# Turning x with a diagonal of inverse roots, and one split of the attention stage in another place

## The chip, the cores and the metric

The kernel runs on one core of one Trainium2 chip. The metric is the device time of one execution in microseconds (us). TensorE (PE) multiplies into PSUM banks, VectorE (DVE) and ScalarE (ACT) work on SBUF and PSUM, GpSimd (POOL) issues a few DMAs and clears a few tiles, SyncE (SP) issues the DMAs of the weights. Each engine runs its own instructions in the order in which they are written, and the engines wait for each other on semaphores.

## What is computed

Two transformer blocks, one after the other, over 256 tokens of width 1024, each of two layers, all in fp32. The reference, cut to the parts that matter here:

```python
def rms_norm(x, g):
    x32 = x.astype(jnp.float32)
    y = x32 * lax.rsqrt(jnp.mean(x32 * x32, axis=-1, keepdims=True) + RMS_EPS)
    return (y * g.astype(jnp.float32)).astype(x.dtype)

def modulate_pre(x, g_pre, shift, scale):
    return rms_norm(x, g_pre) * (1.0 + scale[:, None, :]) + shift[:, None, :]

# first block, each layer: feed-forward, mixer, feed-forward, each behind such a norm
h = modulate_pre(x, g[0, 0], mod[:, 0, 0], mod[:, 0, 1])
y = swiglu_ffn(h, ffn_w_in[layer, 0], ffn_w_out[layer, 0])
x = gated_post_add(x, y, g[0, 1], mod[:, 0, 2], 0.5)
# second block, each layer: the same three behind a norm with a gain alone
h = h + HALF * _swiglu(_rmsnorm(h, ffn1_norm[l]), ffn1_w_in[l], ffn1_w_out[l])
# mixer of the first block's second layer: attention of 16 heads with compressed, selected and
# window branches; with 256 tokens all four blocks of 64 are selected
o = g_cmp * o_cmp + g_sel * o_sel + g_win * o_win
```

## The kernel before

The residual stream x lies with tokens on the partitions, as four pieces of 128 tokens x 512 columns: `piece(x, 2 * t + o)` is token half t, column half o. The matmuls of a stage want it turned: features on the partitions, eight chunks j of 128 features x 256 tokens. Each weight half (128 x 1024) comes by DMA into a ring of three tiles, ACT rounds it into `w_hi` (`hi`, L1417), DVE makes the rest `w_lo` (`lo`, L2058), and PE makes three one-pass products of it: hi by hi, hi by lo, lo by hi. The function `advance(to)` on either engine issues these splits up to a half, so a call of it fixes at which place among the engine's other work a split stands.

A planner (`make_plan`) lists the stages. The turn of x occurs twelve times: in the opening (`open_turn`, L635; `open_norm`, L1475), in five norms with modulation (two for layer 0, one for the keys and values, two for layer 1), and in six norms of the second block with a gain alone. A norm goes like this. ACT squares the four pieces with a sum; DVE adds the sums and takes the reciprocal (`inverse`, L2184); ACT takes the root (`root`, L1451) into `rs[:, t]`, and then scales the pieces 0 and 1 of token half 0 into `xs` (L1472); DVE scales the two pieces of token half 1 (`second_scaled`, L2192). PE in `turn` (L619) first makes products of constants that nobody reads (`keep_clock`: 18 of them behind a `post` stage, 10 behind a `half` or `resid` stage, and in the norm in front of the attention the products of `compress` instead), then 16 transposes of 128 x 128 (L630) in the order column half, token half, chunk. The transpose of a chunk's second token half counts `turned`. In `parts_of_h` (L1518) ACT waits for a chunk, applies gain and shift out of PSUM and rounds it, and DVE makes the low part (L2212, L2231). The first weight tile of the stage (`first_tile`, L673) then takes chunk after chunk, six products for each.

The attention stage `nsa` has 16 steps s, a step being one pair of heads for one half of the queries; odd steps have twice as many keys as even ones. In the steps ACT does this (L1677): `high(s - 1)` takes the output of the step before, `copy(s)` takes the turned probabilities for the values product, `exps(s + 2)` makes four exponentials (256 keys where s is odd, 128 where it is even), and then comes one split of the output weights: behind steps 0, 1 and behind each even step from 2 to 14. DVE does in a step `low(s - 1)`, which waits for `high(s - 1)`, then `scaled(s + 1)`, in odd steps `second_copy(s)`, then `biased(s + 2)`, for whose scores it waits, and in even steps the low part of a split. PE does `turned_(s, 0)`, `scores(s + 2)`, in odd steps `turned_(s, 1)`, which waits for `copy(s)`, then `spread_half(s - 1)`, which waits for `low(s - 1)`, and `values(s)`.

Of the kernel before, what the change touches and what calls it, by code (L numbers as in the profile page):

```python
# [14 lines left out]
P = 128  # L15
# [29 lines left out]
ALU = mybir.AluOpType  # L45
# [291 lines left out]
def build(nc, consts_d, vecs_d, c_d, x_d, last_d, cmp_d, lora_d, weights_d, row_d, out_d):  # L337
    with ExitStack() as ctx:
# [117 lines left out]

        xs = carve(23296 - 2048, 4, 512)

# [135 lines left out]
        def _(pe):  # L594
# [24 lines left out]
            def turn(st):  # L619

                if st.mod == (1, 1):
                    compress()
                else:
                    keep_clock(SPARE, KEEP_BEFORE.get(st.x_from, 0))
                pe.wait_ge(front_taken, st.front) if st.front else None
                for o in range(2):
                    for t in range(2):
                        pe.wait_ge(x_scaled[t], 2 * st.turn + o + 1)
                        for j in range(4 * o, 4 * o + 4):
                            ins = nc.tensor.transpose(chunk(st, j)[:, t * P:(t + 1) * P],  # L630
                                                      xs[:, 2 * t + o, j % 4 * P:(j % 4 + 1) * P], K("ident"))
                            if t == 1:
                                ins.then_inc(turned, 1)

            def open_turn(st):  # L635

                pe.wait_ge(consts_landed, 16)
                for o in range(2):
                    for t in range(2):
                        pe.wait_ge(x_scaled[t], o + 1)  # L640
                        for j in range(4 * o, 4 * o + 4):
                            ins = nc.tensor.transpose(half(j // 2, j % 2)[:, t * P:(t + 1) * P],
                                                      xs[:, 2 * t + o, j % 4 * P:(j % 4 + 1) * P], K("ident"))
                            if t == 1:
                                ins.then_inc(turned, 1)
# [765 lines left out]
        def _(act):  # L1411
# [49 lines left out]
            def norm(st):  # L1461
# [6 lines left out]
                for t in range(2):  # L1468
                    root(st, t)
                    if t == 0:  # L1470
                        act.wait_ge(root_ready, 2 * st.norm + 1)
                    fn(xs[:, t, :], piece(x, t), ACT.Identity, scale=rs[:, 0:1]).then_inc(x_scaled[0], 1)  # L1472
                parts_of_h(st)

            def open_norm(st):  # L1475
# [4 lines left out]
                for t in range(2):  # L1480
                    root(st, t)
                for t in range(2):
                    act.wait_ge(root_ready, t + 1)
                    for o in range(2):
                        fn(xs[:, 2 * t + o, :], piece(x, 2 * t + o), ACT.Identity, scale=rs[:, t:t + 1]).then_inc(x_scaled[t], 1)
                for b in range(4):
# [151 lines left out]
            def nsa(st):  # L1638
# [38 lines left out]
                for s in range(16):  # L1677
                    if s:
                        high(s - 1)
                    copy(s)  # L1680
                    if s < 14:
                        exps(s + 2)
                    if s == 14:
                        root_table()
                    if s < 2:
                        advance(st.half + 11 + s)
                    elif s % 2 == 0:
                        advance(st.half + 12 + s // 2)
                high(15)
# [361 lines left out]
        def _(dve):  # L2051
# [139 lines left out]

            def second_scaled(st):  # L2192

                dve.wait_ge(root_ready, 2 * st.norm + 2)
                for o in range(2):
                    ts_(xs[:, 2 + o, :], piece(x, 2 + o), rs[:, 1:2], None, ALU.mult).then_inc(x_scaled[1], 1)

            def norm(st):
# [4 lines left out]
                inverse(st, 1)  # L2203
                second_scaled(st)
                lo_part(st.half + 1, 1)
# [997 lines left out]
```

## Time and profile before

| | us |
|---|---|
| median of 3 runs | 2425.17 |
| lowest and highest | 2424.66, 2427.56 |
| the profiled execution | 2423.72 |
| its span (first to last instruction) | 2421.9 |
| PE busy in it | 2316.7 (96%) |
| mean granted clock of PE | 0.991 of 2.4 GHz |

The profiled execution has its own time, 2423.72 us, of which 1.8 us lie outside the span. Below, a line of the timeline gives the start in us from the span's start, the duration in us of the merged instructions, the engine, the line of the kernel, the operation, what it writes and reads, the shape and the count; in brackets the idle time of the engine before it and what ended it. All calls of ACT have the line of one helper (L1413), and most products of PE the line of another (L601), so instructions are known by their tiles. An fp32 product of PE stands in the trace as two records.

### The profile page before, as it was taken

The numbers are of one execution on the slowest core, as the hardware profiler recorded it, in microseconds if no ns is written. First come the engines' busy times: TensorE is split into PE (matmuls) and PEld (weight loads), VectorE is DVE, ScalarE is ACT, GpSimd is POOL, SyncE is SP. The second block draws the span as 40 slices with busy tenths as digits, with TensorE's granted clock in tenths as the row PEclk, the third lists the DMA queues.
The fourth block names the chain that finished last, engine by engine and source line by source line (L and its number), as shares of the span: only waits on it lengthen the run. The fifth ranks groups of instructions, "written<-read, shape, count | busy, mean of one in ns | idle before, by whom it ended". The sixth has DMA issues, their size and how long they took to land.

```text
span 2421.9 us, 44959 instructions
## 1 busy us (share of the span) xinstructions
PE 2316.7 (96%) x16696; PEld 2056.8 (85%) x16696; DVE 1751.8 (72%) x2806; ACT 1278.8 (53%) x1953; POOL 12.2 (1%) x28
## 2 busy tenths in 40 slices
PE   7999899999999889999999999999999999999998
PEld 7888878888888768888889898888888888988887
DVE  6888888888988767766667675666676675757666
ACT  5445454454445556446446573654454475536444
POOL 0000000000000000000000000000000000000000
PEclk9999999999999999999999999999999999999999
DMA  8886978867997315754555441455555543405553
GB/s 328 276 297 229 322 271 288 296 209 283 323 312 273 114 53 172 239 197 157 190 190 175 133 145 48 157 187 187 190 174 190 190 163 125 148 23 174 198 190 124
DMA packets 130437, 480.66 MB, mean 198 GB/s; under 512 B 14608, under 2 KB 14784, under 8 KB 129776
## 3 DMA queue, kind: packets, MB, share of 16 engines
q1 hardware_dynamic: 128448, 467.62, 57.1%
q0 software_dynamic: 1840, 10.93, 1.2%
q8 instruction: 110, 1.80, 0.3%
q14 instruction: 39, 0.32, 0.0%
HBM read 477.41 MB, written 1.07 MB: 198 GB/s over the span
## 4 chain that ended last, share of the span: by engine, by line
PE 76%; DVE 9%; ACT 8%; issue 5%; DMA 2%; SPq 0%; DVEq 0%; ACTq 0%
PE bank L601 74%; ACT work L1413 3%; ACT w_hi L1413 2%; DVE w_lo L2062 2%; DMA ring<-weights 2%; ACT sq L1413 1%; DVE y L2096 1%; PE bank L630 1%; ACT L1413 1%; ACT h_split L1413 1%; PE bank L1227 0%; DVE work L2486 0%; DVE y L2618 0%; DVE work L2413 0%; DVE y L2254 0%
## 5 line engine op out<-in xcount | busy, mean ns | idle before, releaser
L601 PE MATMUL bank<-h_split,w_hi 128*128 128x256 f32 (+1 forms) x5344 | 1157.5, 337 | 30.1 <-DVE w_lo L2062 12.7
L2062 DVE TENSOR_TENSOR w_lo<-ring,w_hi 128x1024 fp32r<-128x1024 f32 x715 | 871.3, 1222 | 371.6 <-ACT w_hi L1413 370.5
L1413 ACT ACTIVATE w_hi<-ring 128x1024 fp32r<-128x1024 f32 x726 | 765.4, 1057 | 630.9 <-PE bank L601 539.9
L601 PEld LDWEIGHTS bank<-h_split,w_hi 128*128 128x128 f32 x5344 | 906.9, 192 | 124.2 <-issue 21.4
L601 PE MATMUL bank<-h_split,w_lo 128*128 128x256 f32 x3896 | 756.8, 284 | 0.1
L601 PEld LDWEIGHTS bank<-h_split,w_lo 128*128 128x128 f32 x3896 | 616.5, 192 | 24.3 <-DVE w_lo L2062 0.5
L1413 ACT ACTIVATE work<-bank 128x512 f32<-128x512 f32 (+1 forms) x266 | 154.8, 586 | 330.3 <-PE bank L601 300.7
L601 PE MATMUL bank<-w_hi,act_hi 128*128 128x512 f32 x704 | 275.5, 391 | 0.2
L601 PE MATMUL bank<-w_lo,act_hi 128*128 128x512 f32 x704 | 274.9, 391 | 0.0
L601 PE MATMUL bank<-w_hi,act_lo 128*128 128x512 f32 x704 | 274.0, 389 | 0.0
L2096 DVE CUSTOM_DVE_ANT_0 y<-ring,v_first 128x1024 f32<-128x1024 f32 x160 | 189.2, 1219 | 1.2 <-DMA ring<-weights 1.2
L2285 DVE TENSOR_TENSOR work<-work,bank 128x512 f32<-128x512 f32 x153 | 105.0, 686 | 112.5 <-ACT work L1413 112.3
L601 PEld LDWEIGHTS bank<-w_hi,act_lo 128*128 128x128 f32 x704 | 132.2, 188 | 28.2
L601 PEld LDWEIGHTS bank<-w_hi,act_hi 128*128 128x128 f32 x704 | 132.5, 188 | 26.2 <-issue 0.9
L601 PEld LDWEIGHTS bank<-w_lo,act_hi 128*128 128x128 f32 x704 | 132.5, 188 | 24.2
L601 PE MATMUL bank<-w_hi,h_split 128*128 128x512 f32 x352 | 116.9, 400 | 7.1 <-DVE w_lo L2062 2.6
L601 PE MATMUL bank<-work 64*64 64x64 f32 (+9 forms) x2452 | 107.9, 249 | 7.7 <-issue 1.8
L601 PEld LDWEIGHTS bank<-work 64*64 64x64 f32 (+6 forms) x2452 | 85.1, 140 | 28.2 <-issue 15.8
L1413 ACT ACTIVATE work<-work 128x256 f32<-128x256 f32 (+5 forms) x125 | 60.3, 503 | 63.7 <-DVE work L2486 34.3
L601 PEld LDWEIGHTS bank<-w_hi,h_split 128*128 128x128 f32 x352 | 66.6, 189 | 25.6 <-DVE h_split L2510 4.2
L1413 ACT ACTIVATE silu_t<-work 128x256 f32<-128x256 f32 x153 | 62.6, 409 | 35.7 <-DVE work L2285 35.7
L601 PE MATMUL bank<-w_lo,h_split 128*128 128x512 f32 x176 | 69.3, 394 | 0.0
(226 smaller groups left out, 1557.0 us busy)
## 6 DMA issues: line engine op xcount, KB each, us to landing
ring<-weights SPq DMA_DIRECT2D x886, 512.0 KB, 4.9
work<-cmp POOLq DMA_DIRECT2D x1, 4096.0 KB, 15.0
sq<-rows POOLq DMA_DIRECT2D x6, 512.0 KB, 7.1
work<-lora POOLq DMA_DIRECT2D x2, 1024.0 KB, 5.1
x<-x_in SPq DMA_DIRECT2D x1, 1024.0 KB, 5.6
out<-y SPq DMA_DIRECT2D x2, 512.0 KB, 2.6
const_sb<-consts POOLq DMA_DIRECT2D x1, 726.0 KB, 7.8
v_first<-c_in SPq DMA_DIRECT2D x1, 512.0 KB, 3.6
```

The costliest lines, as they stand in the source:

```text
L601: return nc.tensor.matmul(out, lhsT, rhs, start=start, stop=stop, skip_group_check=skip)
L630: ins = nc.tensor.transpose(chunk(st, j)[:, t * P:(t + 1) * P], xs[:, 2 * t + o, j % 4 * P:(j % 4 + 1) * P], K("ident"))
L1413: return nc.scalar.activation(out, in_, f, bias=bias, scale=scale, **kw)
L2062: tt(w_lo[q % SLOTS][:, :], ring[n % RING][:, c * HALF:(c + 1) * HALF], w_hi[q % SLOTS][:, :].bitcast(F32), ALU.subtract).then_inc(halves_ ...
L2096: ins = nc.vector.tensor_tensor_reduce(out=y[:, g * D:(g + 1) * D], in0=w[:, g, :], in1=cond[:, :], scale=1.0, scalar=0.0, op0=ALU.mult, o ...
L2285: tt(summed[:, hh % 2], corr[:, hh % 2], both_banks(hh)[:, :, 0], ALU.add).then_inc(sides_summed, 1)
```

## The change

In the norms, ACT no longer scales x. It makes `diagonal`, two tiles of 128 x 128: the identity with row i multiplied by the inverse root of token i, for either token half (`diagonal_of`). PE takes an ordinary fp32 product of the unscaled x (stationary) with this diagonal (moving), which gives the turned and scaled chunk in one. It does the eight chunks of token half 0, then the eight of token half 1. The scaling by DVE and the tile `xs` are gone. `x_scaled[t]` counts once in a norm where it counted twice. In the attention stage, ACT's splits behind the even steps 2 to 14 now stand in the odd steps 3 to 15, between `copy(s)` and `exps(s + 2)`; that of step 1 stands in step 1, in front of its exponentials instead of behind them; that of step 0 stays.

```diff
-        xs = carve(23296 - 2048, 4, 512)
+        diagonal = carve(23296 - 2048, 2, P)
...
-                for o in range(2):
-                    for t in range(2):
-                        pe.wait_ge(x_scaled[t], 2 * st.turn + o + 1)
+                for t in range(2):
+                    pe.wait_ge(x_scaled[t], st.turn + 1)
+                    for o in range(2):
                         for j in range(4 * o, 4 * o + 4):
-                            ins = nc.tensor.transpose(chunk(st, j)[:, t * P:(t + 1) * P],
-                                                      xs[:, 2 * t + o, j % 4 * P:(j % 4 + 1) * P], K("ident"))
+                            ins = mm(chunk(st, j)[:, t * P:(t + 1) * P], piece(x, 2 * t + o)[:, j % 4 * P:(j % 4 + 1) * P],
+                                     diagonal[:, t, :], True, True)
                             if t == 1:
                                 ins.then_inc(turned, 1)
...
                 for t in range(2):
                     root(st, t)
-                    if t == 0:
-                        act.wait_ge(root_ready, 2 * st.norm + 1)
-                    fn(xs[:, t, :], piece(x, t), ACT.Identity, scale=rs[:, 0:1]).then_inc(x_scaled[0], 1)
+                    diagonal_of(st, t)
                 parts_of_h(st)
+
+            def diagonal_of(st, t):
+
+                act.wait_ge(root_ready, 2 * st.norm + t + 1)
+                fn(diagonal[:, t, :], K("ident"), ACT.Identity, scale=rs[:, t:t + 1]).then_inc(x_scaled[t], 1)
...
                     copy(s)
+                    if s % 2:
+                        advance(st.half + 12 + s // 2)
                     if s < 14:
                         exps(s + 2)
                     if s == 14:
                         root_table()
-                    if s < 2:
-                        advance(st.half + 11 + s)
-                    elif s % 2 == 0:
-                        advance(st.half + 12 + s // 2)
+                    if s == 0:
+                        advance(st.half + 11)
                 high(15)
...
-            def second_scaled(st):
-
-                dve.wait_ge(root_ready, 2 * st.norm + 2)
-                for o in range(2):
-                    ts_(xs[:, 2 + o, :], piece(x, 2 + o), rs[:, 1:2], None, ALU.mult).then_inc(x_scaled[1], 1)
```

`open_turn` and the opening's norm are changed in the same way as `turn` and `norm`.

## Rows read from the trace of the kernel before

**Rows 1.** The page's busy time, share of the span and instructions of each engine.

```profile
PE 2316.7 (96%) x16696; PEld 2056.8 (85%) x16696; DVE 1751.8 (72%) x2806; ACT 1278.8 (53%) x1953; POOL 12.2 (1%) x28
```

**Rows 2.** Timeline of a modulated norm: ACT, the transposes, the first product.

```profile
329.57 0.72 ACT L1413 ACTIVATE work<-x,small 128x512 f32<-128x512 f32 x1
...
330.43 2.05 PE L630 MATMUL bank<-const_sb,work 128*128 128x128 f32 x16 [2.00 <-ACT work L1413]
...
331.41 0.57 ACT L1413 ACTIVATE y<-bank,mods,pre_gain 128x256 f32<-128x256 f32 x1 [0.41 <-PE bank L630]
...
333.02 0.47 PE L601 MATMUL bank<-h_split,w_hi 128*128 128x256 f32 x2 [0.54 <-DVE h_split L2231]
```

**Rows 3.** The same of the norm in front of the attention.

```profile
785.32 1.97 PE L630 MATMUL bank<-const_sb,work 128*128 128x128 f32 x16
...
786.20 0.57 ACT L1413 ACTIVATE y<-bank,mods,pre_gain 128x256 f32<-128x256 f32 x1 [0.76 <-PE bank L630]
```

**Rows 4.** The same of a norm with a gain alone.

```profile
1298.06 0.72 ACT L1413 ACTIVATE work<-x,small 128x512 f32<-128x512 f32 x1
...
1298.93 2.05 PE L630 MATMUL bank<-const_sb,work 128*128 128x128 f32 x16 [0.62 <-ACT work L1413]
...
1299.82 1.57 ACT L1413 ACTIVATE h_split<-bank,vec_sb 128x256 fp32r<-128x256 f32 x4 [0.33 <-PE bank L630]
...
1300.96 0.47 PE L601 MATMUL bank<-h_split,w_hi 128*128 128x256 f32 x2
```

**Rows 5.** Groups of PE instructions by shape, 208.2 to 212.3 us (18 constant products).

```profile
L601 PE MATMUL bank<-const_sb 128*128 128x128 f32 x36 | 4.2, 275 | 0.0
```

**Rows 6.** Timeline of PE: fp32 products with a new stationary tile each.

```profile
1362.48 0.82 PE L601 MATMUL bank<-sq,work 128*128 128x256 f32 x4
1363.13 0.82 PE L601 MATMUL bank<-sq,const_sb 128*128 128x256 f32 x4
```

**Rows 7.** Timeline of ACT in the attention: an even step's end, the odd step.

```profile
853.36 0.39 ACT L1413 ACTIVATE work<-work 128x128 f32<-128x128 f32 x1
...
853.75 1.04 ACT L1413 ACTIVATE w_hi<-ring 128x1024 fp32r<-128x1024 f32 x1
854.70 0.26 ACT L1413 ACTIVATE h_split<-bank 128x128 fp32r<-128x128 f32 x1
854.85 0.58 ACT L1413 ACTIVATE work<-bank 128x512 f32<-128x512 f32 x1
857.65 0.51 ACT L1413 ACTIVATE work<-work 128x256 f32<-128x256 f32 x1 [2.21 <-DVE work L2486]
```

**Rows 8.** Timeline of PE and DVE beside it.

```profile
853.31 1.13 PE L601 MATMUL bank<-work 64*128 64x256 f32 x8
855.58 0.63 PE L877 MATMUL bank<-const_sb,work 128*128 128x128 f32 x4 [1.14 <-DVE work L2501]
...
854.98 0.29 DVE L2510 TENSOR_TENSOR h_split<-bank,h_split 128x128 fp32r<-128x128 f32 x1 [1.27 <-ACT h_split L1413]
```

**Rows 9.** Timeline of PE behind step 1, and of ACT in step 14.

```profile
840.26 0.50 PE L601 MATMUL bank<-w_hi,h_split 128*128 128x512 f32 x1 [0.37 <-DVE h_split L2510]
...
902.02 1.06 ACT L1413 ACTIVATE w_hi<-ring 128x1024 fp32r<-128x1024 f32 x1 [0.15 <-PE bank L601]
902.98 0.26 ACT L1413 ACTIVATE h_split<-bank 128x128 fp32r<-128x128 f32 x1
```

**Rows 10.** Busy time by stretch; after the engines PE's granted clock, DMA share, GB/s.

```profile
215.90:219.30 3.40, 3.40 (x18) 3.40 (x17) 3.07 (x8) 3.23 (x8) 0.00 (x0) 0.50 0.42 124
...
1110.20:1113.60 3.40, 3.40 (x19) 3.40 (x18) 2.56 (x6) 3.18 (x9) 0.00 (x0) 0.50 0.41 129
...
20.00:25.00 5.00, 5.00 (x25) 5.00 (x26) 4.83 (x8) 2.01 (x4) 0.00 (x0) 1.00 0.76 205
```

**Rows 11.** Timeline of PE in the opening: the transposes, the first product.

```profile
12.62 3.96 PE L642 MATMUL bank<-const_sb,work 128*128 128x128 f32 x16 [12.62 <-ACT work L1413]
...
19.87 0.80 PE L601 MATMUL bank<-h_split,w_hi 128*128 128x256 f32 x2 [3.29 <-DVE h_split L2142]
```

More of the change, by code:

```diff
@@ L637, in open_turn @@
                 pe.wait_ge(consts_landed, 16)
-                for o in range(2):
-                    for t in range(2):
-                        pe.wait_ge(x_scaled[t], o + 1)
+                for t in range(2):
+                    pe.wait_ge(x_scaled[t], 1)
+                    for o in range(2):
                         for j in range(4 * o, 4 * o + 4):
-                            ins = nc.tensor.transpose(half(j // 2, j % 2)[:, t * P:(t + 1) * P],
-                                                      xs[:, 2 * t + o, j % 4 * P:(j % 4 + 1) * P], K("ident"))
+                            ins = mm(half(j // 2, j % 2)[:, t * P:(t + 1) * P], piece(x, 2 * t + o)[:, j % 4 * P:(j % 4 + 1) * P],
+                                     diagonal[:, t, :], True, True)
                             if t == 1:
@@ L1481, in open_norm @@
                     root(st, t)
[L1482 to L1485, printed above, removed]
+                    diagonal_of(st, t)
                 for b in range(4):
@@ L2190, in inverse @@
                 nc.vector.reciprocal(ms[:, t:t + 1], ms[:, t:t + 1]).then_inc(inv_ready, 1)
-            def second_scaled(st):
-                dve.wait_ge(root_ready, 2 * st.norm + 2)
-                for o in range(2):
-                    ts_(xs[:, 2 + o, :], piece(x, 2 + o), rs[:, 1:2], None, ALU.mult).then_inc(x_scaled[1], 1)
             def norm(st):
@@ L2203, in norm @@
                 inverse(st, 1)
-                second_scaled(st)
                 lo_part(st.half + 1, 1)
```

## The prediction

> **What bounds the kernel now.** I read the page's busy shares first, then the timeline of each place that the diff touches, and asked there which wait ends last. PE is busy for 2316.7 us of the span of 2421.9 us [rows 1], so whatever keeps PE waiting or gives it more to do comes out in the time, unless it falls into one of its few gaps. The diff touches two kinds of gap. In a norm PE stands between its constant products and the turn until ACT has scaled the first piece: 2.00 us of idle time, released by ACT [rows 2]; behind the turn it waits 0.54 us more for the first chunk's low part. In the attention PE is less busy, and ACT, PE and DVE hand one chain round: there ACT's split of a weight half (1.04 us) stands at the even step's end, and both `high` and `copy` start right behind it, at 854.70 and 854.85 [rows 7]. PE waits 1.14 us there and DVE 1.27 us [rows 8]. So I cost the norms by the chain root, diagonal, turn, first chunk, and the attention by the period of two steps.
>
> **The norms: what goes and what comes.** ACT's scaling of a piece (0.72 us) goes from in front of the turn [rows 2]. In its place ACT writes one tile of 128 x 128. The trace has no such instruction with a scale from a column; the nearest are 0.26 us (out of PSUM, a plain copy) and 0.39 us (from SBUF, with a bias from a column) [rows 7]. I take 0.39 us, which is like it in source and operand. PE then starts 0.33 us earlier. DVE's two scalings (0.88 us together) go too; they released only the second token half, and with the diagonal nothing of DVE's stands in the turn, so I count them at nothing; the half split behind them and the DMA that it frees on SP's queue come 0.9 us sooner, while the next halves still wait for ACT.
>
> The 16 transposes become 16 fp32 products. A transpose is one record in the trace (16 in a norm), issued about 0.11 us apart where nothing waits: 2.05 us for 16 with two short waits among them, the last 0.27 us long [rows 2]. An fp32 product of the same shape is two records: 18 constant products are 36 records in 4.2 us, or 0.112 us for a record and 0.22 us for a product [rows 5]. These reuse one stationary tile. With a new one each time, two products, one of 256 and one of 128 moving columns, take 0.65 us from group to group [rows 6], which is again 0.22 us for each 128 columns. So 0.22 us is the price, with both rows within 3%, and the turn is 16 x 0.22 = 3.5 us of PE instead of 1.8.
>
> The new order delays the first chunk besides. Before, it was complete behind 5 transposes. Now all eight chunks of token half 0 come first, and it is complete behind 9 products.
>
> A modulated norm [rows 2]: diagonal done at 329.57 + 0.39, PE starts 0.14 us later (as behind the scaling: 329.57 + 0.72 to 330.43), at 330.10. Eight products end at 331.86; the ninth's second record begins 0.11 us later and releases ACT some 0.31 us after that, at 332.28. It was 331.41: +0.87 us. PE has issued all 16 at 333.6, and the first real product would come at 333.02 + 0.87 = 333.89, so the chunk still releases it. In the norm in front of the attention, no wait for ACT's scaling ended PE's idle time, it came at 785.32 from its other products, so an earlier diagonal gives nothing [rows 3]: 785.32 + 2.18 = 787.50 against 786.20, +1.3 us. A norm with a gain alone [rows 4]: PE starts at 1298.06 + 0.39 + 0.15 = 1298.60, ACT gets the first chunk at 1300.78 against 1299.82 (+0.96), but PE is through with its 16 products only at 1302.1 against a first real product at 1300.96 (+1.16, since here the low part is ready sooner). I take 1.1 us. Behind it PE runs six products for a chunk (0.7 us) and ACT delivers chunks faster than that at first, so the delay is not caught up. Sum: 4 x 0.87 + 1.3 + 6 x 1.1 = 11.4 us, all on the path; between 8 us (diagonal 0.26 us, and 0.3 us of each delay caught up in the small waits behind the first tile) and 14 us.
>
> **The attention.** With the split gone from the even step, `high` starts at 853.75 instead of 854.70, as it does behind the exponentials of a step without a split, and `copy` follows. PE's scores end their issue at 854.4 [rows 8], so `turned_(s, 1)` can come at about 854.63 instead of 855.58, and DVE is idle and takes `low` at 854.04 instead of 854.98. All that follows moves by 0.95 us. The split now stands behind `copy`, from 854.49 to 855.53. Behind it on ACT are queued the exponentials, whose scores are biased by DVE: they came at 857.65 [rows 7] and come at 856.70 now, 1.2 us behind the split's end, so the new place costs nothing. If that cover were gone it would cost up to 1.04 us each. Its low part on DVE comes later in the order, its slot's last user ran a step before, and the ring has landed it long ago. Six even steps (2 to 12) gain 0.95 us each, 5.7 us. In step 14 `high` follows the split at 902.98 just when PE's values are done [rows 9]: nothing. In step 1 PE was only 0.37 us idle before `spread_half` [rows 9]: 0.4 us. Together 6.1 us, between 3 us (PE's order binds as it does in step 1) and 7.3 us (all eight at 0.95 us less what PE can't follow).
>
> **The opening.** Its 16 transposes took 3.96 us at half clock [rows 11]; as products they take 16 x 0.44 = 7.0 us at that clock, from somewhat earlier on, since PE waits for one small tile instead of a piece, so the first real product, at 19.87, comes up to 2.2 us later. But behind 19.87 PE still ran at half clock: 25 products in 5.0 us, 0.20 us each, against 0.12 us at full clock [rows 10] (its clock column has no record so early). If 7 us of products bring the clock up before, as much as 5.0 x (1 - 0.12 / 0.20) = 2 us of that comes back, and up to 1.7 us more within the turn itself. Both can't come in full, since PE is idle again between the turn and the first real product. I take 0, between -1.9 and +1.5 us.
>
> **The clock.** In three of the eleven norms the granted clock fell to 0.50 (1.2 GHz) at the turn, behind PE's idle time there; the first and the last are shown [rows 10]. It cost there some 0.8 us on average, since transposes had few columns and part of the low stretch lay over waits. Now the idle time is 0.4 us shorter, which makes such a fall rarer, but a low stretch of 3.4 us that meets the products costs 1.7 us. Three at 0.8 us against one or two at 1.7 us: I take 0, between -2.4 and +2.7 us. The Trainium skill ("TensorE: Matmul & The Clock Gate", Part 4: PE-mode transpose) says that transposes don't count as activity for the clock gate as products do, which would put this on the side of the gain; no row here separates that from the idle time in front.
>
> **The sum.** 11.4 - 6.1 + 0 + 0 = +5.3 us: 2423.72 becomes 2429.0 in the terms of the profiled execution. That one lies 1.45 us below the median of the runs, 2425.17, so the predicted time is 2430.5 us.
>
> **The rivals.** *The clock stays up* (not slower): the dense products and the shorter gaps keep PE at full clock through every norm (-2.4 us) and bring it up in the opening (-1.9 us): 5.3 - 4.3 = +1.0 us, 2426.2. For it speaks that a turn without a fall exists at 2.00 us of idle time [rows 2]; against it that constant products of 4 us right in front didn't prevent the falls. With attention at its best (-1.2 us) and the norms caught up (-3.4 us) it turns into a gain of 3.6 us, and past 0.2% only with more: it decides for faster from a norm cost under 5 us on. *The clock falls into the doubled turn*: +2.7 and +1.5 us on top, 2434.7. *The split finds no idle place*: if the half hasn't landed or its slot isn't free in the odd step, the exponentials wait and the 6.1 us don't come: 2436.6; the idle 2.2 us of ACT there speak against it [rows 7]. *A product costs four transposes.* Then 16 x 0.22 us more for each of eleven norms would be +39 us, 2469; the records of rows 5 speak against it. The Trainium skill says so of fp32 in the same page's Terms (the transpose mode is four times faster); the trace shows twice, 0.22 against 0.11 us.
>
> **How the numbers follow.** About 0.2% (4.85 us) is what a measurement can tell from no change, so the bounds are 2420.3 and 2430.0. The forecast has 0.60, its own range +1 to +9.5 us (2426 to 2434.7), and its centre lies nearly on the upper bound: 0.32 slower, 0.28 same. The clock staying up 0.17: 0.11 same, 0.06 faster. The clock falling into the turn 0.12, slower. No place for the split 0.08, slower. Four transposes 0.02, slower. One in a hundred for a gain of another kind. That is 0.07 faster, 0.39 same, 0.54 slower. The range is 2423.5 to 2437.
>
> **What would show it.** In the profile after: products of `bank<-x,work` as 32 records for a norm in about 3.6 us, ACT's diagonal at 0.39 us, its first chunk 2.7 us behind the diagonal's start instead of 1.8; a period of two attention steps shorter by 0.95 us, `high` right behind the exponentials. Wrong would be the prediction if the first real product moved by less than 0.5 us against ACT's root, if a product took another time than 0.22 us, or if the exponentials of the odd steps began right behind the split.

## The result

The changed kernel takes 2435.73 us (median of 12 runs, 2429.57 to 2440.05), the kernel before 2426.48 us (12 runs, 2423.01 to 2432.1). The ratio is 1.0040 with a 95% interval of 1.0031 to 1.0048: slower by 9.7 us (7.5 to 11.6), past the 0.2% that separates a difference from none. The forecast was 2430.5 us, +5.3 us, with a range of 2423.5 to 2437. The sign is right and the time lies in the range; the price of the norms was put too low.

The profiled execution of the changed kernel took 2435.91 us, span 2434.1 us; before it was 2423.72 and 2421.9 us. Its page has, against rows 1:

```profile
PE 2335.5 (96%) x16888; PEld 2078.2 (85%) x16888; DVE 1743.3 (72%) x2784; ACT 1271.5 (52%) x1951; POOL 12.2 (1%) x28
...
L601 PE MATMUL bank<-work,x 128*128 128x128 f32 x384 | 49.1, 290 | 22.9 <-ACT work L1413 22.9
```

PE has 192 records more: 12 turns of 32 instead of 16. ACT and DVE have less to do, by 7.3 and 8.5 us, and PE has 19 us more, in a kernel that PE binds.

Timeline of a modulated norm of the changed kernel, to be held against rows 2 (columns as there: start, duration, engine, line, operation, shapes, count, idle time before and its releaser):

```profile
333.89 0.40 ACT L1413 ACTIVATE work<-const_sb,small 128x128 f32<-128x128 f32 x1
...
334.44 3.81 PE L601 MATMUL bank<-work,x 128*128 128x128 f32 x32 [1.68 <-ACT work L1413]
...
336.81 0.56 ACT L1413 ACTIVATE y<-bank,mods,pre_gain 128x256 f32<-128x256 f32 x1 [1.89 <-PE bank L601]
...
338.42 0.35 PE L601 MATMUL bank<-h_split,w_hi 128*128 128x256 f32 x1 [0.17 <-DVE h_split L2224]
```

The diagonal takes 0.40 us where the scaling took 0.72, and PE starts 0.55 us behind its start instead of 0.86. From there to the first chunk on ACT it is 2.37 us (336.81 less 334.44) instead of 0.98, and to the first real product 3.98 us instead of 2.59. From the start of ACT's instruction to the first real product: 4.53 us against 3.45 us, so +1.08 us.

The norm in front of the attention, against rows 3:

```profile
790.32 3.84 PE L601 MATMUL bank<-work,x 128*128 128x128 f32 x32
...
792.71 0.56 ACT L1413 ACTIVATE y<-bank,mods,pre_gain 128x256 f32<-128x256 f32 x1 [2.67 <-PE bank L601]
...
794.33 0.47 PE L601 MATMUL bank<-h_split,w_hi 128*128 128x256 f32 x2 [0.17 <-DVE h_split L2224]
```

A norm with a gain alone, against rows 4:

```profile
1301.99 0.40 ACT L1413 ACTIVATE work<-const_sb,small 128x128 f32<-128x128 f32 x1
...
1302.54 3.81 PE L601 MATMUL bank<-work,x 128*128 128x128 f32 x32 [0.30 <-ACT work L1413]
...
1304.82 1.57 ACT L1413 ACTIVATE h_split<-bank,vec_sb 128x256 fp32r<-128x256 f32 x4 [1.84 <-PE bank L601]
...
1306.10 0.36 PE L601 MATMUL bank<-h_split,w_hi 128*128 128x256 f32 x1
```

Here the first real product has no idle time in front: it starts when the 32 records are issued, 3.56 us behind the turn's start, though ACT has had the first chunk for 1.3 us. From ACT's instruction to it, 4.11 us against 2.90 us: +1.21 us.

In the attention, ACT's timeline shows the split in its new place, against rows 7:

```profile
858.43 0.40 ACT L1413 ACTIVATE work<-work 128x128 f32<-128x128 f32 x1 [1.84 <-DVE work L2479]
...
859.99 0.25 ACT L1413 ACTIVATE h_split<-bank 128x128 fp32r<-128x128 f32 x1
860.15 0.57 ACT L1413 ACTIVATE work<-bank 128x512 f32<-128x512 f32 x1
860.62 1.05 ACT L1413 ACTIVATE w_hi<-ring 128x1024 fp32r<-128x1024 f32 x1
...
862.94 0.51 ACT L1413 ACTIVATE work<-work 128x256 f32<-128x256 f32 x1 [1.27 <-DVE work L2479]
```

`high` and `copy` follow the short exponentials at once, and behind the split ACT still waits 1.27 us for the scores. The waits of PE (for what, us in total, times, longest) show what that is worth, first those of the kernel before, then of the changed one:

```profile
PE bank L877 <- DVE work L2501: 6.9, 6, 1.2
```

```profile
PE bank L877 <- DVE work L2494: 1.2, 6, 0.2
```

L2501 before is L2494 after. 5.7 us of waiting are gone in six steps, 0.95 us each.

To see where the rest of the time went I compared when the same product starts in two traces, and took the growth of that distance over stretches of the program. Times are those of the kernel before; e_attn and e_norm are experiments below (the attention's edit alone, the norms' edit alone):

| stretch | changed | e_attn | e_norm |
|---|---|---|---|
| opening, to 63.6 us | +0.82 | +1.19 | -0.08 |
| turn at 216 us (clock fell in the kernel before) | +0.68 | +0.06 | +0.69 |
| turn at 330 us | +0.99 | +0.28 | +0.98 |
| turn at 523 us (clock fell in the kernel before) | +0.63 | -0.28 | +0.64 |
| turn at 785 us | +1.52 | 0.00 | +1.50 |
| attention, 830.6 to 902.1 us | -6.63 | -6.62 | +0.02 |
| turn at 917 us | +1.00 | +0.01 | +1.01 |
| turn at 1110 us (clock fell in the kernel before and in the changed one) | +1.41 | -0.16 | -0.15 |
| five norms with a gain alone, 1298 us and later | +6.14 | +0.03 | +6.14 |
| all the rest, the program unchanged | +5.6 | +1.6 | +8.2 |
| whole | +12.2 | -3.9 | +19.0 |

At the edited turns and in the attention the kernels with the same edit agree to 0.02 us, but for 1110 us, where the clock fell in one and not in the other. In the opening they don't: the changed kernel and e_norm have the same program there and stand 0.9 us apart, and e_attn, whose opening is that of before, stands highest of the three. In the stretches that no kernel changes, single executions differ by several us, in steps of falls of the clock and waits for weights. So I read the edits off the traces and their sum off the medians.

### The profile page after: what moved, and what is told of

It is laid out like the page before. It is cut to its first block, busy times and chain, and to the rows that moved or that the text cites. A ratio compares the mean times of both kernels' runs of the same rounds, so it can differ in the third digit from the quotient of the medians.

```text
span 2434.1 us, 45319 instructions
## 1 busy us (share of the span) xinstructions
PE 2335.5 (96%) x16888; PEld 2078.2 (85%) x16888; DVE 1743.3 (72%) x2784; ACT 1271.5 (52%) x1951; POOL 12.2 (1%) x28
## 4 chain that ended last, share of the span: by engine, by line
PE 76%; DVE 9%; ACT 8%; issue 5%; DMA 2%; SPq 0%; DVEq 0%; ACTq 0%
PE bank L601 75%; ACT work L1413 2%; DVE w_lo L2062 2%; ACT w_hi L1413 2%; DMA ring<-weights 2%; DVE y L2096 1%; ACT sq L1413 1%; ACT L1413 1%; ACT h_split L1413 1%; PE bank L1227 0%; DVE work L2479 0%; ACT y L1413 0%; DVE y L2611 0%; DVE work L2406 0%; DVE y L2247 0%
## 5 line engine op out<-in xcount | busy, mean ns | idle before, releaser
L601 PE MATMUL bank<-work,x 128*128 128x128 f32 x384 | 49.1, 290 | 22.9 <-ACT work L1413 22.9
```

The lines of the kernel that those rows point to most:

```text
L601: return nc.tensor.matmul(out, lhsT, rhs, start=start, stop=stop, skip_group_check=skip)
```

## The experiments

All of them were timed beside the kernel before on the same chip. Since the chips differ a little, the ratios are compared, and 0.1% is 2.43 us.

**The attention's edit alone (e_attn).**

```diff
                     copy(s)
+                    if s % 2:
+                        advance(st.half + 12 + s // 2)
                     if s < 14:
                         exps(s + 2)
                     if s == 14:
                         root_table()
-                    if s < 2:
-                        advance(st.half + 11 + s)
-                    elif s % 2 == 0:
-                        advance(st.half + 12 + s // 2)
+                    if s == 0:
+                        advance(st.half + 11)
```

> The kernel before with the attention's edit alone; turn and norms as before. If the attention's gain is real and separate from the norms (theory A, as in the comparison of the two traces, where the distance of the same product shrinks by 0.94 to 0.95 us in each of six periods), it runs 6 to 7 us faster than before, a ratio of 0.9972 to 0.9976, and the span of the steps shrinks by 0.95 us for two steps. Rival: the distance shrank there only because the trace of after had lost time just in front of it (a different place of the low clock), and the edit gives at most 3 us.

Measured: 2420.36 us (12 runs), ratio 0.9978 (0.9967 to 0.9989), -5.3 us (-8.0 to -2.7). Its trace loses the same 5.7 us of waiting at L877 and 6.62 us over the attention. The interval alone would leave room for the rival's 3 us; the trace, with the same steps of 0.95 us and nothing lost in front of them, does not. The gain is there when nothing else is changed.

**The norms' edit alone (e_norm).** The changed kernel with the lines above put back as they were.

> The changed kernel with the attention as before: diagonal and products in all twelve turns, nothing else. My prediction's terms give +11.4 us for it. The comparison of the traces says more: 1.07 us for a modulated norm, 1.2 for one with a gain alone, 1.5 in front of the attention, 0.9 in the opening, together 14 us. So +11.4 (ratio 1.0047) if the rest of the measured slowdown comes from something that only both edits together cause or from chance, and +14 to +16 us (1.0058 to 1.0066) if the turns cost more than I priced. In both cases e_attn and this one should add up to the changed kernel.

Measured: 2442.96 us (6 runs), ratio 1.0069 (1.0054 to 1.0084), +16.7 us (13.1 to 20.4). The two edits add up: -5.3 and +16.7 make +11.4 us, and both together measured +9.7, with intervals of 2 to 4 us. The norms' share was forecast at 11.4 us; it is larger, 15.0 us as the difference of the changed kernel and e_attn, and 16.7 us here, whose interval begins at 13.1.

**The order of the products put back (e_order).** In `turn` alone:

```diff
-                for t in range(2):
-                    pe.wait_ge(x_scaled[t], st.turn + 1)
-                    for o in range(2):
+                for o in range(2):
+                    for t in range(2):
+                        pe.wait_ge(x_scaled[t], st.turn + 1)
                         for j in range(4 * o, 4 * o + 4):
```

> The changed kernel, but its products in the old order: column half outside, token half inside, so that the first chunk is complete behind 5 products instead of 9; in the opening the order stays as changed. If the wait for the first chunk is what costs (theory A for modulated norms), these win until PE's 16 products bind instead: ACT gets the first chunk 0.9 us sooner, the first real product comes 0.3 to 0.4 us sooner in each of five, and nothing changes in the six with a gain alone, where the products themselves bind: 1.5 to 2.5 us faster than the changed kernel. Rival: the order is the whole loss and the price of a product none: then it gains 1 us in every turn, 10 us in all, and is as fast as the attention's edit alone.

Measured: 2431.4 us (10 runs), ratio 1.0023 (1.0012 to 1.0034), 4.1 us less than the changed kernel, where 1.5 to 2.5 us was expected. Its timeline of PE in a modulated norm and in one with a gain alone, then of ACT in both:

```profile
334.92 3.81 PE L601 MATMUL bank<-work,x 128*128 128x128 f32 x32 [1.70 <-ACT work L1413]
...
1301.12 3.81 PE L601 MATMUL bank<-work,x 128*128 128x128 f32 x32 [0.32 <-ACT work L1413]
1304.68 0.49 PE L601 MATMUL bank<-h_split,w_hi 128*128 128x256 f32 x2
```

```profile
336.39 0.57 ACT L1413 ACTIVATE y<-bank,mods,pre_gain 128x256 f32<-128x256 f32 x1 [1.00 <-PE bank L601]
...
1302.51 1.57 ACT L1413 ACTIVATE h_split<-bank,vec_sb 128x256 fp32r<-128x256 f32 x4 [0.94 <-PE bank L601]
```

The first chunk now comes 1.47 us behind PE's start in the modulated norm and 1.39 us in the other. In the modulated norms the first real product is then only 0.7 us later than before, and 0.5 us of that is caught up behind the first weight tile: against the changed kernel 0.40 us at the first product and 0.85 us behind the tile, which is twice what was expected. PE no longer waits there, and the product starts 3.56 us behind the turn's start, when the 32 records are through. In the norms with a gain alone nothing is gained: the first real product starts at 3.56 us as it did. There PE's own 32 records bind, whatever their order.

**The new order with transposes (e_neworder).** The kernel e_attn with

```diff
-                for o in range(2):
-                    for t in range(2):
+                for t in range(2):
+                    for o in range(2):
                         pe.wait_ge(x_scaled[t], 2 * st.turn + o + 1)
```

> The attention's edit with the old norm (scaling by ACT and DVE, transposes), but the transposes in the new order: token half outside, column half inside. The kernel with the attention's edit alone ran at 2420.4 us. With the two that keep the products (new order 2435.7 us, old order 2431.4 us) this fills the fourth field of a table: transposes or products, old or new order. My theory: the first chunk needs 9 transposes instead of 5, and the second four of them wait for ACT's scaling of piece 1, which ends 0.7 us behind that of piece 0, so a norm loses about 0.5 us and the kernel 11 x 0.5 = 5.5 us: 2426 us, as much as the order cost with products (4.3 us). Rival: with transposes of 0.11 us the order is hidden behind the waits that are there anyway, the kernel stays at 2420 to 2422 us, and the order costs only because the products are long.

Measured: 2426.7 us (11 runs), ratio 0.9998 (0.9989 to 1.0007), 4.8 us more than e_attn, as the first theory said. PE in the norm at 910 us, first e_attn, then e_neworder:

```profile
910.44 2.06 PE L630 MATMUL bank<-const_sb,work 128*128 128x128 f32 x16 [2.12 <-ACT work L1413]
913.03 0.47 PE L601 MATMUL bank<-h_split,w_hi 128*128 128x256 f32 x2 [0.54 <-DVE h_split L2231]
```

```profile
913.04 2.15 PE L630 MATMUL bank<-const_sb,work 128*128 128x128 f32 x16 [2.12 <-ACT work L1413]
916.16 0.47 PE L601 MATMUL bank<-h_split,w_hi 128*128 128x256 f32 x2 [0.97 <-DVE h_split L2231]
```

The wait in front of the first product grows from 0.54 to 0.97 us, and the product comes 0.53 us later against the turn's start; in the norms with a gain alone it is 0.53 us too. These are the four transposes more in front of the first chunk, 0.11 us each, and 0.1 us of waiting more within the turn (2.15 against 2.06 us). With this the four combinations stand, all with the attention's edit, as the difference from the kernel before in us:

| | column half outside | token half outside |
|---|---|---|
| transposes of scaled x | -5.3 (e_attn) | -0.5 (e_neworder) |
| products with the diagonal | +5.6 (e_order) | +9.7 (the changed kernel) |

The products cost 10.9 and 10.2 us, the order 4.8 and 4.1 us, each cell being good to 2 or 3 us. That the sums agree doesn't make the two prices independent. Where the clock is up in both traces, the new order costs a modulated norm 0.85 us with products and 0.45 us with transposes, behind the first weight tile, and a norm with a gain alone nothing with products and 0.53 us with transposes. Over five and six norms this comes to some 4 and 5 us, which is alike by chance.

**Half of the products twice (e_twice).**

```diff
-                            ins = mm(chunk(st, j)[:, t * P:(t + 1) * P], piece(x, 2 * t + o)[:, j % 4 * P:(j % 4 + 1) * P],
-                                     diagonal[:, t, :], True, True)
+                            for _ in range(1 + t):
+                                ins = mm(chunk(st, j)[:, t * P:(t + 1) * P], piece(x, 2 * t + o)[:, j % 4 * P:(j % 4 + 1) * P],
+                                         diagonal[:, t, :], True, True)
```

> The changed kernel, with each product of token half 1 in a turn issued twice (same output, so nothing changes but the time): 8 more products of 0.223 us in each of the twelve turns, 1.79 us a turn. If PE's own work binds the first real product in the norms with a gain alone (six), each of them moves by 1.8 us. In the other norms the first chunk's way over ACT and DVE ends 0.4 us behind the last product, so they move by 1.4 us, and the opening, where PE waits 1.0 us or more behind its turn, by under 1 us. Sum 6 x 1.8 + 5 x 1.4 + 0.5 = 18.3 us: 2454 us. Rival: if the turn is bound by the chunk's way everywhere, only the doubled products ahead of the first chunk's end count (0.22 us a norm) and what the later chunks lose is covered by the six products per chunk behind: 2440 us or less.

Measured: 2448.74 us (4 runs), ratio 1.0090 (1.0075 to 1.0106), 12.1 us more than the changed kernel, where 18.3 us was expected by the theory and under 4.3 us by the rival. Its trace:

```profile
1310.23 5.60 PE L601 MATMUL bank<-work,x 128*128 128x128 f32 x48 [0.30 <-ACT work L1414]
1315.59 0.48 PE L601 MATMUL bank<-h_split,w_hi 128*128 128x256 f32 x2
```

5.36 us from the turn's start to the first real product instead of 3.56: +1.80 us, and in the other four of these norms +1.79 us. A product more in such a norm is a product's 0.223 us on the path. In the modulated norms with the clock up it was +1.37 us at the first product, as expected, but 0.43 us of it and more was caught up behind the first weight tile, which I had not counted, and the opening gave nothing (its turn is not doubled in this kernel). In the trace all the turns together are some 16.5 us longer than in the changed kernel (with the clock fallen in two of them, in one there), and the execution 14.5 us; the rest down to the 12.1 us of the ratios was not located.

**The split behind the exponentials (e_behind).** The kernel before, with the split in the same odd steps, but behind `exps(s + 2)` and `root_table()`.

> The kernel before, with the attention's splits moved to the same steps as in the change (odd 3 to 15, step 1 too), but behind the exponentials instead of in front of them. Theory: the gain of 5.6 us comes from the place in front of the exponentials, where ACT waits anyway; behind them the split stands in front of high and copy again, now of the even steps, and each of the two-step periods is as long as before or up to 0.5 us longer: 2425 to 2429 us. Rival: it is the step's parity that counts (the even steps' copy isn't on the path, since only odd steps have a second turned group that waits for it), and the kernel gains the 5 us here too: 2421 us.

Measured: 2427.55 us (11 runs), ratio 1.0005 (0.9996 to 1.0014): no gain, as the first theory said. ACT in a period:

```profile
849.22 0.51 ACT L1413 ACTIVATE work<-work 128x256 f32<-128x256 f32 x1 [2.21 <-DVE work L2486]
...
851.20 1.04 ACT L1413 ACTIVATE w_hi<-ring 128x1024 fp32r<-128x1024 f32 x1
852.14 0.26 ACT L1413 ACTIVATE h_split<-bank 128x128 fp32r<-128x128 f32 x1
```

PE's waits in it, and for the second the kernel before:

```profile
PE bank L877 <- DVE work L2501: 1.2, 6, 0.2
PE bank L601 <- DVE h_split L2510: 9.4, 8, 1.7
```

```profile
PE bank L601 <- DVE h_split L2510: 2.2, 5, 0.8
```

The wait for `scaled` is gone here as well (1.2 instead of 6.9 us), and the same time comes back half a period later, at `spread_half`, which waits for `low`, which waits for `high` behind the split. One split a period in front of `high` costs 0.95 us in either step. What gained in the change is the place in front of the exponentials, where ACT has time, not the step.

**The opening as before (e_open).** The changed kernel with `open_turn` and the opening's norm of before (`xs` and transposes), all other turns with the diagonal.

> The changed kernel with the opening as before: scaled pieces and transposes there, diagonal and products in the eleven norms. Theory A: in the opening DVE's chain of row sums and splits is as long as PE's work, so the first chunks' delay of 1.0 us stays although PE got its full clock earlier; the old opening gives back 0.9 us. Theory B: the clock gained there balances the delay, so this kernel is within 0.3 us of the changed one. The traces at 60 us from the start tell it, the medians hardly.

Measured: 2435.92 us (6 runs), ratio 1.0045 (1.0029 to 1.0060); the changed kernel has 1.0040. No difference shows, though the interval, 3.8 us either way, could not show one of 0.9 us. In the opening of the changed kernel (against rows 11) the turn takes 5.59 us:

```profile
11.94 5.59 PE L601 MATMUL bank<-work,x 128*128 128x128 f32 x32 [11.94 <-ACT work L1413]
20.88 0.50 PE L601 MATMUL bank<-h_split,w_hi 128*128 128x256 f32 x2 [3.35 <-DVE h_split L2142]
...
45.85 0.50 PE L601 MATMUL bank<-h_split,w_hi 128*128 128x256 f32 x2 [1.08 <-DVE h_split L2142]
```

And its busy time by stretch, as in rows 10:

```profile
20.00:25.00 5.00, 4.12 (x34) 4.12 (x35) 4.64 (x10) 2.06 (x3) 0.00 (x0) 1.00 0.48 147
```

The first product comes 1.01 us later, but the clock is up by then: the trace's clock record is at 1.00 from 15.7 us on, within the turn, whose records come 0.213 us apart up to there and 0.111 us behind it, and there are 34 products between 20 and 25 us instead of 25, though the first of them starts only at 20.88. At 25 us the changed kernel is 1.2 us ahead. It doesn't keep this: at 45.85 us PE waits 1.08 us for DVE's low part, and at 63.6 us the distance is +0.82 us, while e_attn, whose opening is that of before, stands at +1.19 us there. Over all traces the five kernels with products in the opening stand at -0.1 to +1.3 us at that point, the seven with transposes, the kernel before among them, at -0.1 to +1.2 us. PE was faster through the opening than what feeds it.

**PE's idle time in front of the turns filled (e_keep, a_keep, e_fill).** The kernel e_attn, the changed kernel, and e_attn again:

```diff
-KEEP_BEFORE = {"post": 18, "half": 10, "resid": 10}
+KEEP_BEFORE = {"post": 24, "half": 10, "resid": 10}
```

in e_keep and a_keep, and in e_fill

```diff
+KEEP_BEFORE = {"post": 26, "half": 12, "resid": 12}
```

> The attention's edit with the old norm (2420.4 us), and 24 instead of 18 constant products in front of the turns behind a post stage (five, one of which is in the opening's reach or not). They fill 1.34 us of the 2.0 to 2.5 us in which PE stands idle there, and cost nothing by themselves. Theory: the granted clock falls at these turns because of the idle time in front; with 0.7 to 1 us left of it the falls there go (the trace shows the clock at 1.00 over all of these turns), worth 0.5 to 0.8 us for each of the three or four, 2418 us. Rival: the falls don't hang on this idle time; as many turns stay at 0.50 and the time is 2420 to 2421 us.

> The changed kernel (2435.7 us) with 24 instead of 18 constant products in front of the turns behind a post stage, 1.34 us of PE's idle time there, which is 1.7 us and more. In the kernel with the old norm and the attention's edit the same filling took away the four falls of the clock at turns and the low stretches shrank from 46.9 us in all to 22.7 us in the profiled execution, while the median moved by 1.3 us only (2420.4 to 2419.1). Theory: the clock is worth little here; the changed kernel has one fall at a turn and 44.8 us of low stretches in its profiled execution, so 0 to 2 us come back: 2434 to 2436 us, and the products' price stays. Rival: the falls are what made the norm's edit cost 15 us instead of 11.4 us: then 3 to 4 us come back, 2432 us.

> The attention's edit with the old norm, and PE's idle time in front of the turns filled further: 26 instead of 18 constant products behind a post stage (1.8 us of at least 2.0 us of idle time), 12 instead of 10 behind the others (0.45 us of 0.62 us). All of it lies in idle time, so nothing is added to the path. With 24 and 10 it ran at 2419.1 us, without at 2420.4 us. Theory: no fall of the clock at any turn, time 2418 to 2419 us. Rival: the rest of the idle time is too short here and there, the products push the transposes back: up to 5 x 0.2 + 6 x 0.1 us = 1.6 us more, 2420 to 2421 us.

Measured: e_keep 2419.09 us (9 runs), ratio 0.9973 (0.9963 to 0.9983); a_keep 2435.03 us (6 runs), ratio 1.0043 (1.0031 to 1.0055); e_fill 2418.71 us (8 runs), ratio 0.9975 (0.9965 to 0.9985). Against e_attn's 0.9978 and the changed kernel's 1.0040 none of them is a measurable difference. At the place of rows 2, the timeline of e_fill's turn, of e_keep's turn, and then the busy time by stretch of e_keep and of e_attn around it:

```profile
330.94 2.05 PE L630 MATMUL bank<-const_sb,work 128*128 128x128 f32 x16 [0.22 <-ACT work L1413]
```

```profile
330.60 2.05 PE L630 MATMUL bank<-const_sb,work 128*128 128x128 f32 x16 [0.66 <-ACT work L1413]
```

```profile
320.00:338.00 18.00, 16.54 (x121) 15.03 (x119) 14.42 (x33) 14.81 (x37) 0.00 (x0) 1.00 0.41 152
```

```profile
332.00:335.40 3.40, 3.40 (x17) 3.40 (x18) 2.97 (x7) 2.56 (x6) 0.00 (x0) 0.51 0.19 57
```

At the five turns with the longest idle time in front, the clock fell to 0.50 (1.2 GHz) in three in the kernel before (idle time of the five 2.0 to 2.5 us), in four in e_attn (the same idle times), in one in the changed kernel (1.7 to 2.2 us), and in none of fifteen in e_keep, a_keep and e_fill (0.2 to 1.2 us). So the falls at the turns hang on the idle time, as the theory said. The time does not hang on them much: e_keep's profiled execution had 22.7 us at the low clock against 46.9 in e_attn's, and the medians differ by 1.3 us. The falls elsewhere stay: e_fill, with no fall at a turn either, had 36.0 us, and a_keep 37.4 us. a_keep has the changed kernel's time with no fall at these turns, so the changed kernel's one fall there did not make it slow. PE's waits for ACT's scaling, in e_attn and then in e_fill:

```profile
PE bank L630 <- ACT work L1413: 14.1, 10, 2.5
```

```profile
PE bank L630 <- ACT work L1413: 3.3, 8, 0.7
```

10.8 us of waiting are filled, and the time is what it was: constant products in an idle time end no wait, they only keep the clock.

e_attn, e_keep and e_fill beat both the kernel before and the changed one, each on its chip. By the medians e_fill is the lowest, 5.6 us under the kernel before there, by the ratios e_keep; the three can't be told apart.

## Why the prediction was right, and what it mis-sized

*What bounds the kernel.* Right. PE has 19 us more to do, and what was located of the slowdown lies in its work and waits; 8.5 us less on DVE and 7.3 us less on ACT brought nothing that shows.

*The diagonal.* Forecast 0.39 us from a row with the same source and kind of operand; 0.40 us measured. PE's start 0.14 us behind its end; measured 0.15.

*A product at 0.22 us.* Right: records follow each other at 0.1117 us, so 0.223 us a product, with the stationary tile new each time as forecast from rows 5 and 6. The case of four transposes is out; a transpose's 0.11 us makes it two.

*The first chunk.* Mis-sized. Forecast 2.18 us from PE's start to ACT; measured 2.37 us. The ninth product's second record begins 1.97 us behind the start, not 1.87 us (the first product of a turn takes 0.07 us longer than the others, and 17 records at 0.1117 make another 0.03), and the release took 0.40 us where 0.31 was taken. In the norms with a gain alone it did take 0.31 us; the trace of before had told them apart, 0.45 us from the start of the fifth transpose to ACT in a modulated norm and 0.37 us in one with a gain alone. Modulated norms with the clock up cost 1.08 us for 0.87, the one before the attention 1.51 us for 1.3. A fifth of a microsecond in a term that occurs five times is one microsecond in all.

*The norms with a gain alone.* Forecast 1.1 us; measured 1.21 to 1.23. The figure worked out from rows 4 was 1.16, and I rounded it down; over six norms the 0.1 us is 0.7 us. That nothing is caught up behind was right. e_twice and e_order show that PE's records bind there, as the working said.

*The norms' sum.* Forecast 11.4 us with a range of 8 to 14. The turns show 12.4 us in the trace (the stretches of the table), with three falls of the clock before and one after in them, and 10.8 us in e_norm's, with none after; at the rates of the turns where the clock is up in both it would be 4 x 1.0 + 1.5 + 6 x 1.23 = 12.9 us. The runs show 15.0 us (changed kernel against e_attn) and 16.7 us (e_norm against the kernel before). The term of the sum that was mis-sized is this one, by 1 to 1.5 us in what the traces show at the turns and by some 3 us more outside of them. I had allowed at the low end for delays that are caught up, and at the high end for hardly anything. Those 3 us are within what the intervals leave (the ratio of e_attn alone is known to 2.7 us either way), and no experiment located them: filling the idle time (a_keep) and the old opening (e_open) didn't give them back.

The traces give a hint that they are not all scatter. In the stretches that no kernel changes, from 63.6 us on, the six kernels with products took 3.6 to 8.3 us more than the kernel before (5.2 us on average), the other five with transposes 0.1 to 3.9 us more. Half of it lies between 225.7 and 324.0 us, behind the turn at 216 us: +0.5 to +4.3 us with products (2.6 on average), -1.1 to +0.9 us with transposes, and all six with products had 6.8 us at the low clock there, where the kernel before and four of the five had 3.4 us. So a later start behind the turn may well bring a fall of the clock more in that stretch. With one traced execution of each kernel this is not shown, and the cause stays open.

*What made up the norms' price.* The forecast had it as the longer products and the later first chunk together. The four combinations split it: 10 to 11 us for products instead of transposes, 4 to 5 us for the order. My working had both in one sum and could not tell what either would cost alone. In the norms with a gain alone it is the products for certain (with the old order +1.2 us as well), in the modulated ones the order decides: with the old one 0.14 us is left of the 1.0 us behind the first weight tile (in front of the attention 0.6 of 1.5 us).

*The attention.* Forecast -6.1 us (six times 0.95 and 0.4); the trace shows -0.94 or -0.95 in each of the six periods and -6.6 us over the stretch, the runs -5.3 us and, from e_norm to the changed kernel, -7.0 us. The 0.9 us beside the six periods is step 1, forecast at 0.4 us since PE had stood only 0.37 us idle there [rows 9]. That row lay right behind a low stretch (833.7 to 837.1 us), in which PE had fallen behind and used up the wait. With the clock up and the old place of the split PE waits 1.53 us there (e_norm), in the changed kernel 0.58 us:

```profile
848.80 0.50 PE L601 MATMUL bank<-w_hi,h_split 128*128 128x512 f32 x1 [1.53 <-DVE h_split L2503]
```

```profile
847.44 0.50 PE L601 MATMUL bank<-w_hi,h_split 128*128 128x512 f32 x1 [0.58 <-DVE h_split L2503]
```

The cover was named rightly, too: ACT still waits for the scores behind the split, 1.27 us where 1.2 was forecast. The rival by which the split finds no idle place is out.

*The opening.* Forecast 0, as the difference of a later first product and a clock that is up sooner. Both came (+1.0 us and the clock up within the turn), and by the traces the sum is nothing that stands out of their scatter of 1.3 us at 63.6 us; e_open's runs are too coarse for it. The reason at the end was one I had not named: DVE feeds this stage, and takes back what PE gains.

*The clock.* Forecast 0. In the profiled executions the low stretches add up to 44.0 us before and 44.8 us after. The falls at the turns became rarer (three to one), as the rival in which the clock stays up says, and others stand in dense stretches instead (at 247.8, 548.2 and 1360.5 us in the changed kernel). The one fall that met the products cost 1.6 us (5.13 us to the first real product at 1111 us, 3.56 us at the same turn of e_norm), where 1.7 us was forecast. Neither clock rival came: a_keep, with no fall at any of those turns, is as slow. The Trainium skill ("TensorE: Matmul & The Clock Gate", Part 4: PE-mode transpose) says that transposes don't count as activity for the gate as products do. The opening agrees in part. In all five kernels with products there the clock came up during the turn (between 14.8 and 15.9 us); in six of the seven with transposes the clock's record starts only at 24.7 us or later, and the products up to there stand 0.2 us apart. But in e_behind, with the same 3.96 us of transposes from 12.60 us on, its record starts with 1.00 at 16.43 us and falls at 19.84 us, behind the idle time:

```profile
20.00:23.00 3.00, 3.00 (x14) 3.00 (x15) 2.88 (x4) 1.03 (x2) 0.00 (x0) 0.50 0.67 188
```

So transposes brought the clock up there, and the two kinds differ in length, too. At the turns it had no weight that shows: behind 2.0 to 2.1 us of idle time the clock fell at two of eight turns with transposes, behind 2.2 us at six of fifteen with products. The idle time in front did.

*The time.* 2435.73 us lies in the range, but beyond the 2434.7 us (+9.5 us) at which the forecast's own part of it ended: the range reached further only by rivals that did not come. Of the 4.4 us between +5.3 and +9.7 us, 3.6 us are the norms' term and 0.8 us the attention's, by the runs. That the time still lies in the range is in part luck.

## What to carry to other kernels

When PE binds, work that is taken from idle engines and put on PE is paid in full wherever its own instructions end last, and a chain that hands over chunk by chunk should produce the first chunk whole before it starts the others: here the order alone was a third of the norms' price. A step that another engine's chain doesn't need belongs where its own engine waits anyway, in front of what it waits for; the same step behind it cost a full 0.95 us a period, in either step. A change of two parts should be timed part by part: a gain of 5 us was hidden in a net loss of 10.

## What the runs showed of the hardware

Two fp32 records of 128 columns for a product against one for a transpose, each 0.11 us: a transpose is twice as fast as the product that replaces it. A product takes the same with a new stationary tile as with a standing one, 0.112 us a record in both. The granted clock's falls follow PE's longer idle times, but not each time. At the five turns with the longest idle time in front, over all twelve traces:

| idle time in front, us | what follows | the clock fell at the turn |
|---|---|---|
| 2.5 | transposes | 11 of 12 |
| 2.2 | products | 6 of 15 |
| 2.0 to 2.1 | transposes | 2 of 8 |
| 1.7 to 1.8 | products | 0 of 10 |
| 0.2 to 1.2 | either | 0 of 15 |

The clock also falls within dense work shortly behind such an idle time. The changed kernel, the wait and then the stretch:

```profile
246.61 0.47 PE L601 MATMUL bank<-h_split,w_hi 128*128 128x256 f32 x2 [2.38 <-DVE w_lo L2062]
```

```profile
247.80:251.20 3.40, 3.40 (x19) 3.40 (x18) 3.33 (x7) 0.21 (x1) 0.00 (x0) 0.50 0.89 270
```

PE was busy all of these 3.40 us and did 19 records where it does some 30 at full clock. The runs of one kernel on one chip scatter by 10 us and more (e_attn 2415.06 to 2426.91), those of e_fill by 1.9 us (2417.25 to 2419.17, 8 runs). What quiets them is not shown: e_keep has no fall at these turns either, and scattered by 7 us.
